# First projection from x without the norm's factor, and six reordered places between stages

### What does this kernel compute?

```python
h = rmsnorm(x, w['norm_mix'])            # x * rsqrt(mean(x*x) + eps) * g, per position
proj = h @ w['w_in']                     # z | x,B,C | dt | q | kv | 3 gates per head | q_mem | merge gates
# SSD branch:    causal conv on x,B,C; silu; dt = softplus(dt_raw + bias); chunked scan; y*silu(z); rmsnorm; @ w_ssd_o
# NSA branch:    compressed keys/values (silu(rows @ w1) @ w2, rmsnorm, rope), causal softmax attention
# memory branch: 4-head cross-attention into 256 tokens
x = x + (sum_i sigmoid(gate_i) * (branch_i @ w_i)) @ w['w_out']
u = rmsnorm(x, w['norm_ffn']) @ w['w_up']; u = causal_dwconv(u)
x = x + (silu(u[..., :D_FF]) * u[..., D_FF:]) @ w['w_down']
```

### Which lines change?

In the first stage x itself, times the norm's gain and without its factor, is split into high and low parts (`plain`), and six weight tiles are multiplied with it: the tile of step sizes and gates, which now has a weight slot and an input array of its own (`lone_ring`, `w_first`), and the first five z tiles. Their results are multiplied by the factor when VectorE takes them out of PSUM. The sum of squares is gathered on VectorE, and TensorE sums it over partitions once. The normed x is made meanwhile, for the rest. The order of tiles becomes 10 z, 12 x/B/C, then rounds of six. The remaining constants come behind the first weights, on SyncE's queue. Elsewhere: `merge_ssd` waits for the split of its input by halves; `compress_rows` copies the value rows on ScalarE and loads the table of Ln and Exp ahead; `attend_prompt` adds the causal mask by matmuls ahead of the scores' own, and for the first two pairs VectorE scales the queries and GpSimd makes the two mask tiles; `merge_nsa` casts its first two weight tiles after the small query copies.

```diff
--- before.py
+++ after.py
@@ -284,22 +284,16 @@
                                      start=start and k == 0 and wn + xn == 0, stop=stop and k == size - 1 and wn == 1)
         last.then_inc(self.used, 1)
-    def multiply_pair(self, pe, out, x, parts, ready):
-        for k in range(KC):
-            pe.wait_ge(ready, k + 1)
-            for b in range(2):
-                if k == 0:
-                    pe.wait_ge(self.low, b + 1)
-                for wn, xn in ((0, 0), (0, 1), (1, 0)):
-                    for n, part in enumerate(parts):
-                        last = pe.matmul(out(b, n), self.ring[:, b, wn, k], x[:, xn, k, part],
-                                         start=k == 0 and wn + xn == 0, stop=k == KC - 1 and wn == 1)
-                if k == KC - 1:
-                    last.then_inc(self.used, 1)
+    def multiply_chunk(self, pe, b, k, out, x, parts):
+        if k == 0:
+            pe.wait_ge(self.low, b + 1)
+        for wn, xn in ((0, 0), (0, 1), (1, 0)):
+            for n, part in enumerate(parts):
+                last = pe.matmul(out(n), self.ring[:, b, wn, k], x[:, xn, k, part],
+                                 start=k == 0 and wn + xn == 0, stop=k == KC - 1 and wn == 1)
+        if k == KC - 1:
+            last.then_inc(self.used, 1)
     def finished(self, eng, i, u):
@@ -430,14 +424,15 @@
         following.begin(block)
-def project_ssd(nc, d, c, tiles_of_c, h, zt, xbct, tails, conv_s, dt_raw, gates_raw, w, results, scratch, seg, rows_landed, masked):
-    Z_FIRST, X_FIRST, SIX = 6, 4, 6
+def project_ssd(nc, d, c, tiles_of_c, h, zt, zt_at, xbct, xbct_at, tails, conv_s, dt_raw, gates_raw, w, results, scratch, seg, rows_landed, masked):
+    Z_FIRST, X_FIRST, SIX = 10, 12, 6
+    PLAIN, LAG = 5, 4
     rounds = (XBC - X_FIRST) // 4
-    lead = 1 + Z_FIRST + X_FIRST
-    tiles_all = 1 + DI + XBC
+    lead = Z_FIRST + X_FIRST
+    tiles_all = DI + XBC
     assert Z_FIRST + 2 * rounds == DI and lead + SIX * rounds == tiles_all
...
         s = Stage(nc, ctx)
@@ -447,14 +442,22 @@
         pp = s.ps("ssd_pp", [P, 2, 2, 512])
...
         x, sq, n2 = xbct[:, 0:KC, :], acc, pad[:, :, CONV - 1:]
+        sq_sum = n2[:, 0]
+        plain = s.over("nx_plain", [P, 2, KC, COLS], F32R, xbct_at + 4 * KC * COLS)
         r = s.sb("nx_r", [P, COLS])
...
         QUARTER = KC // PIECES
+        PLAIN_EVACUATED, PLAIN_AHEAD = (2, 4, 6), (1, 4, 6)
+        lone_at = zt_at + 4 * Z_FIRST * COLS
+        lone_ring = s.over("ssd_lone_ring", [P, 2, KC, P], F32R, lone_at)
+        lone_raw = s.over("ssd_lone_raw", [P, KC, P], F32, lone_at + 8 * KC * P)
+        assert 12 * KC * P <= 4 * (DI - Z_FIRST) * COLS
+        lone_landed, lone_high, lone_low, lone_used = (s.sem("ssd_lone_" + v) for v in ("landed", "high", "low", "used"))
         steps = StepSizes(s, d, c, dt_raw, *results, scratch, total[0:2 * SSD_HEADS, 0, :], total[:, 1, :])
...
         first_landed, rest_landed = s.sem("consts_first"), s.sem("consts_rest")
-        squared, summed, logged, scaled, normed, high, low = (s.sem("nx_" + v) for v in (
-            "squared", "summed", "logged", "scaled", "normed", "high", "low"))
+        squared, gathered, summed, logged, scaled, normed, high, low, plain_high, plain_low = (s.sem("nx_" + v) for v in (
+            "squared", "gathered", "summed", "logged", "scaled", "normed", "high", "low", "plain_high", "plain_low"))
         state_landed, evacuated, convolved = s.sem("ssd_state_landed"), s.sem("ssd_evacuated"), s.sem("ssd_convolved")
...
         block = ctx.enter_context(nc.Block())
@@ -462,11 +465,13 @@
         @block.sync
...
             sp.dma_start(tiles_of_c[0][:], d["consts_first"]).then_inc(first_landed, 16)
+            sp.dma_start(lone_raw[:], d["w_first"].rearrange("a p k m -> (a p) k m")).then_inc(lone_landed, 16)
             for n in range(PIECES):
...
                 w.load_piece(sp, 0, b)
+            sp.dma_start(tiles_of_c[1][:], d["consts_rest"]).then_inc(rest_landed, 16)
             steps.load(sp)
...
             w.begun = True
@@ -482,6 +487,8 @@
         @block.gpsimd
         def _(pool):
+            pool.wait_ge(lone_high, 1)
+            pool.tensor_tensor(lone_ring[:, 1], lone_raw[:], lone_ring[:, 0].bitcast(F32), ALU.subtract).then_inc(lone_low, 1)
             w.write_low(pool)
...
             for v in range(FIRST_ROWS):
@@ -492,9 +499,9 @@
         @block.tensor
         def _(pe):
-            def tile(i, u):
+            def tile(i, u, src=h):
                 pe.wait_ge(evacuated, i * 2 + (u + 1))
-                w.multiply(pe, i, u, lambda n: pp[:, u, n, 0:HALF], h, 0, HALF_PARTS)
+                w.multiply(pe, i, u, lambda n: pp[:, u, n, 0:HALF], src, 0, HALF_PARTS)
             def some(first, stop):
                 with pe.Fori(first, stop) as i:
@@ -502,55 +509,80 @@
                         tile(i, u)
             pe.wait_ge(first_landed, 16)
-            for k in range(KC):
-                pe.wait_ge(squared, k + 1)
-                for n, part in enumerate(HALF_PARTS):
-                    mm = pe.matmul(total[:, n, 0:HALF], c["ones"][:], sq[:, k % 2, part], start=k == 0, stop=k == KC - 1)
-                mm.then_inc(summed, 1)
-            w.multiply_pair(pe, lambda b, n: pp[:, b, n, 0:HALF], h, HALF_PARTS, low)
+            def lone_chunk(k):
+                pe.wait_ge(plain_low, k + 1)
+                for wn, xn in ((0, 0), (0, 1), (1, 0)):
+                    for n, part in enumerate(HALF_PARTS):
+                        last = pe.matmul(steps.pair[:, n, 0:HALF], lone_ring[:, wn, k], plain[:, xn, k, part],
+                                         start=k == 0 and wn + xn == 0, stop=k == KC - 1 and wn == 1)
+                if k == KC - 1:
+                    last.then_inc(lone_used, 1)
+            pe.wait_ge(lone_low, 1)
+            for k in range(KC + LAG):
+                if k < KC:
+                    lone_chunk(k)
+                if k == KC - 1:
+                    pe.wait_ge(gathered, KC - 1)
+                    for n, part in enumerate(HALF_PARTS):
+                        mm = pe.matmul(total[:, n, 0:HALF], c["ones"][:], sq_sum[:, part], start=True, stop=True)
+                    mm.then_inc(summed, 1)
+                if k >= LAG:
+                    w.multiply_chunk(pe, 0, k - LAG, lambda n: pp[:, 0, n, 0:HALF], plain, HALF_PARTS)
+            for t in range(1, PLAIN):
+                tile(t // 2, t % 2, plain)
+            pe.wait_ge(low, KC)
+            tile(2, 1)
+            some(3, 4)
+            tile(4, 0)
             pe.wait_ge(rest_landed, 16)
-            some(1, 3)
             steps.pe_rows(pe)
-            some(3, 4)
+            tile(4, 1)
             steps.pe_sums(pe)
-            some(4, tiles_all // 2)
-            tile(tiles_all // 2, 0)
+            some(5, tiles_all // 2)
         @block.scalar
         def _(act):
-            act.dma_start(tiles_of_c[1][:], d["consts_rest"]).then_inc(rest_landed, 16)
             act.preload_act_table_set("natural_log_exp_and_others")
+            act.wait_ge(first_landed, 16)
+            act.wait_ge(lone_landed, 16)
+            act.copy(lone_ring[:, 0], lone_raw[:]).then_inc(lone_high, 1)
             for k in range(KC):
...
                     act.wait_ge(x_landed[k // QUARTER], 16)
-                if k >= 2:
-                    act.wait_ge(summed, k - 1)
-                act.activation(sq[:, k % 2, :], x[:, k, :], ACT.Square).then_inc(squared, 1)
-            w.write_first(act)
-            act.wait_ge(summed, KC)
-            act.wait_ge(first_landed, 16)
+                act.activation(plain[:, 0, k, :], x[:, k, :], ACT.Copy, scale=c["norm_mix"][:, k:k + 1]).then_inc(
+                    plain_high, 1)
+                if k >= 3:
+                    act.wait_ge(gathered, k - 2)
+                act.activation(sq[:, k % 2, :] if k else sq_sum, x[:, k, :], ACT.Square).then_inc(squared, 1)
+                if k == LAG:
+                    w.write_high(act, 0, 0)
+            w.write_high(act, 0, 1)
+            act.wait_ge(summed, 1)
             act.activation(halves(r[:]), total[:, :, 0:HALF], ACT.Ln, scale=1.0 / D_MODEL,
...
             for k in range(KC):
+                if k in PLAIN_AHEAD:
+                    t = PLAIN_AHEAD.index(k)
+                    w.write_ahead(act, t // 2, t % 2, False)
                 act.wait_ge(normed, k + 1)
...
             steps.act_a(act)
-            w.write_ahead(act, 0, 0, False)
-            w.finished(act, 0, 0)
-            act.copy(halves(dt_raw[:]), pp[0:SSD_HEADS, 0, :, 0:HALF])
-            act.copy(halves(gates_raw[:]), pp[GATE_ROW:GATE_ROW + 3 * HEADS, 0, :, 0:HALF]).then_inc(evacuated, 1)
+            for t in range(len(PLAIN_AHEAD), PLAIN):
+                w.write_ahead(act, t // 2, t % 2, False)
             def z_tile(i, u, n, last=False):
...
                 act.activation(halves(at(zt, n)), pp[:, u, :, 0:HALF], ACT.Silu).then_inc(evacuated, 1)
-            def x_tile(i, u, t, b, last=False):
```

(102 more changed lines are left out.)

### Where does the old version spend its time?

How to read it: one execution, slowest core, us unless ns; L and a number is a source line. 1 busy time by engine, 2 the same in 40 slices (tenths; PEclk the granted TensorE clock), 3 DMA queues, 4 the chain that set the end, 5 groups by cost and what they waited for, 6 DMA issues and landing times. The chain is left out here.

```text
span 1739.0 us, 33511 instructions
## 1 busy us (share of the span) xinstructions
PE 1634.0 (94%) x12964; PEld 1485.1 (85%) x12964; DVE 962.3 (55%) x1526; ACT 701.4 (40%) x1401; POOL 682.9 (39%) x376
## 2 busy tenths in 40 slices
PE   6999998887999999979998999999999999999999
PEld 5999996556899998546666899988799999999999
DVE  4577676997511463167773355533164688888200
ACT  4333336886511431245554324334323444444221
POOL 2334345985444333034444340012243444444443
PEclk9999998988999999979999999999999999999999
DMA  4222334552223554123003325445323222222233
GB/s 141 86 80 89 96 109 167 204 190 105 78 92 95 187 158 128 53 83 137 1 1 94 138 86 182 170 139 209 150 96 136 85 97 85 96 87 91 85 95 117
DMA packets 62845, 196.33 MB, mean 113 GB/s; under 512 B 7748, under 2 KB 20548, under 8 KB 59332
## 3 DMA queue, kind: packets, MB, share of 16 engines
q1 hardware_dynamic: 61444, 192.97, 33.2%
q10 hardware_dynamic: 1312, 2.14, 0.4%
HBM read 173.95 MB, written 22.14 MB: 113 GB/s over the span
## 5 line engine op out<-in xcount | busy, mean ns | idle before, releaser
L271 POOL TENSOR_TENSOR mm_ring<-mm_raw,mm_ring 128x1024 fp32r<-128x1024 f32 x153 | 376.1, 2459 | 689.7 <-ACT mm_ring L244 550.5
L244 ACT CAST mm_ring<-mm_raw 128x1024 fp32r<-128x1024 f32 x160 | 167.8, 1049 | 489.4 <-PE up_pp L283 229.1
L283 PE MATMUL up_pp<-h,mm_ring 128*128 128x260 f32 x2112 | 254.6, 283 | 2.6 <-DVE h L3087 2.0
L283 PEld LDWEIGHTS up_pp<-h,mm_ring 128*128 128x128 f32 x2112 | 254.0, 188 | 3.0 <-issue 3.0
L283 PE MATMUL ssd_pp<-h,ssd_ring 128*128 128x260 f32 x1872 | 227.6, 284 | 3.0 <-POOL ssd_ring L271 3.0
L283 PEld LDWEIGHTS ssd_pp<-h,ssd_ring 128*128 128x128 f32 x1872 | 227.0, 190 | 3.2 <-issue 3.2
L271 POOL TENSOR_TENSOR ssd_ring<-mixed,ssd_ring 128x1024 fp32r<-128x1024 f32 x41 | 99.4, 2425 | 166.3 <-ACT ssd_ring L244 150.4
L283 PE MATMUL up_pp<-act_t,mm_ring 128*128 128x260 f32 x1056 | 127.2, 282 | 2.6 <-POOL mm_ring L271 2.6
L283 PEld LDWEIGHTS up_pp<-act_t,mm_ring 128*128 128x128 f32 x1056 | 127.0, 188 | 2.8 <-issue 2.8
L283 PE MATMUL nq_pp<-h,mm_ring 128*128 128x260 f32 x960 | 119.9, 285 | 1.5 <-DVE nq_swapped L1410 1.5
L283 PEld LDWEIGHTS nq_pp<-h,mm_ring 128*128 128x128 f32 x960 | 117.1, 188 | 2.4 <-DVE nq_swapped L1410 1.7
(11 more groups left out here) (416 smaller groups left out, 2862.3 us busy)
## 6 DMA issues: line engine op xcount, KB each, us to landing
mm_raw<-in_w_up SPq DMA_DIRECT2D x44, 512.0 KB, 3.7
mixed<-in_w_ssd SPq DMA_DIRECT2D x41, 512.0 KB, 3.5
mem_ring<-in_mem_kv SPq DMA_DIRECT2D x16, 1024.0 KB, 5.7
mm_raw<-in_w_ssd_merge SPq DMA_DIRECT2D x24, 512.0 KB, 3.5
mm_raw<-in_w_mkv_qm SPq DMA_DIRECT2D x24, 512.0 KB, 3.6
mm_raw<-in_w_qk SPq DMA_DIRECT2D x20, 512.0 KB, 4.3
sc_seg<-cum_rows SPq DMA_DIRECT2D x16, 512.0 KB, 4.7
mixed<-in_ssd_state SPq DMA_DIRECT2D x16, 512.0 KB, 3.9
```

The costliest lines, as they stand in the source:

```text
L244: act.copy(self.ring[:, b % 2, 0], self.raw[:, b % 2]).then_inc(self.high, 1)
L271: pool.tensor_tensor(self.ring[:, u, 1], self.raw[:, u], self.ring[:, u, 0].bitcast(F32), ALU.subtract).then_inc(self.low, 1)
L283: last = pe.matmul(out(n), self.ring[:, b % 2, wn, k], x[:, xn, chunk + k, part], start=start and k == 0 and wn + xn == 0, stop=stop and k ...
```

### How fast was the old version?

| | before |
|---|---|
| median of 3 runs | 1747.71 us (1745.85 to 1749.52) |
| profiled execution, its own time | 1740.93 us |
| its span in the trace | 1739.0 us |
| TensorE busy (matmul) | 1634.0 us, 94% |
| VectorE busy | 962.3 us, 55% |
| ScalarE busy | 701.4 us, 40% |
| GpSimd busy | 682.9 us, 39% |
| mean granted TensorE clock | 0.974 |

### What was expected?

The prediction took a serial start, with TensorE idle until the normed x exists, as the bound where the change acts first. Its terms 14 + 2.9 + 2.1 + 0.7 + 0.8 = 20.5 us took 1747.7 to about 1727 us, range 1720 to 1737.

### Did it help?

Faster: a run takes 1.6% less time than it did.

| | before | after |
|---|---|---|
| median of five executions | 1747.71 us (1745.85 to 1749.52) | 1718.95 us (1717.05 to 1721.46) |
| ratio of the two | | 0.9838, 95% interval 0.9825 to 0.9852 |
| profiled execution, its own time | 1740.93 us | 1718.95 us |
| its span | 1739.0 us | 1717.1 us |
| mean granted clock in it | 0.974 | 0.977 |

The kernel became 28.8 us faster by the medians, but the two profiled executions differ by only 22.0 us. The execution of before that was profiled was quicker than any of its timed ones. Both numbers have to be explained.

A forecast was written before the change was run, and what follows sets the result against it.

The forecast's parts named there:

- the finer split in `merge_ssd`: `merge_ssd`, gated output: finer waits bring about 0.7 us, as the weights' low part is only there at 465.74 us.
- the mask's new place: Attention, `attend_prompt`: putting the causal mask's matmuls ahead of the scores' own gains nothing.
- Start: six tiles done at about 49 us instead of 63.0, a gain of 14 us.: First stage: six tiles multiplied with x before the factor is known, done near 49 us instead of 63.0; gain 14 us.
- VectorE's work on the chunks as the pace: First stage: two VectorE operations of about 0.7 us for each of eight chunks, some slowed beside GpSimd, set the pace.
- only moved: First stage: step sizes' TensorE work is only moved, and 12 x tiles in a row should keep up with 5.8 us each.
- Value rows copied by ScalarE: `compress_rows`: copying value rows on ScalarE removes most of 2.9 us; 2.9 us in the sum.
- First weight casts of `merge_nsa` later: `merge_nsa`: casting the first weights later removes most of 2.6 us, say 2.1 us.
- One table load less, queries scaled on VectorE: `compress_rows` and `attend_prompt`: one table load less and query scaling on VectorE give perhaps 0.8 us together.
- That every gain stays to the end: Whole kernel: all gains are summed in full, 20.5 us off 1747.7 us, with no term for later loss.
- The rival that would have made the kernel slower: Every round: mask matmuls first, or twelve convolutions behind late step sizes, open a stall; near 1755 us, chance of slower 0.04.
- the two small terms: `merge_ssd`'s finer waits, put at about 0.7 us, and the attention's causal mask first, put at nothing.

### Why the prediction came near the traces in its sum and missed the time

The prediction was a gain of 20.5 us, 1727 us with 1720 as the lower bound. The kernel took 1718.95 us, 28.8 us less than before. Three steps failed: the sum put the clock's difference between executions at nothing, where it was about 7 us; it gave the finer split in `merge_ssd` 0.7 us, where 3.5 us came; and it gave the mask's new place nothing, where 3.0 us came. The main cause of the measured gain is idle time of TensorE that was filled or removed, above all at the start: there TensorE began to multiply weights at 9.0 us instead of 22.7 us, and with the first stage's change alone the kernel was 12.3 us faster, with the later places alone 15.5 us (9.7 and 11.1 us at equal clock, by a fit over 83 executions). About 7 us of the whole are a second effect, a higher mean granted clock (0.976 against 0.971 over the timed executions, at 1.44 us for 0.001, by the same fit).

- *Start: six tiles done at about 49 us instead of 63.0, a gain of 14 us.* Right in size: 48.3 us. The forecast gave VectorE's work on the chunks as the pace, and its operations are seen, 0.75 us for a chunk and 2.85 us beside GpSimd. But this holds only up to 14.5 us; then TensorE waited 1.82 us for the low part of the first z tile's weights from GpSimd, and from 16.28 us it worked without a gap. The Trainium skill, in "GPSIMD Engine Reference", section "Specifications", says that GpSimd shares its SBUF interfaces with VectorE and that VectorE's instructions with two SBUF inputs contend with it; the trace agrees, as 2.85 us for such an instruction beside GpSimd and 0.75 us without shows. At most 2.3 of the 14.7 us are the clock: the first pair of tiles took 14.05 us, partly at half clock, and 11.78 us in a run where filler matmuls kept the clock up. Of the 14.7 us, 12.9 are left at the scan. One loss is a wait of 1.5 us for weights at 61.4 us: ScalarE had five silus of z tiles to catch up on (2.75 us in a row) before it cast the next weight tile. The step "only moved" for the rest of the stage was right but for this.
- *Splitting the output of the scan more finely in `merge_ssd`: 0.7 us, since GpSimd finished the low part of the weights only at 465.74 us.* Wrong, and a misreading: the wait was 3.58 us and went altogether, and the lead of TensorE's work over before grew from 12.9 to 16.4 us. The row was of the ring slot that had just become free, whose weights the *second* half of the tile needs; the first half's weights lay ready in the other slot. After the change TensorE starts the product at 450.19 us, while GpSimd's operation starts only at 450.89.
- *Value rows copied by ScalarE: most of 2.9 us, 2.9 in the sum.* Too large: 1.3 us of the wait stay, the lead grows by 2.0 us.
- *First weight casts of `merge_nsa` later: 2.1 us.* Right: the wait went from 2.6 to 0.7 us.
- *One table load less, queries scaled on VectorE: 0.8 us.* Nearly: 1.2 us, as the lead grows from 18.4 to 19.6 us there.
- *Causal mask's matmuls first: nothing.* Wrong. One of the largest blocks of scores on TensorE takes 2.20 us instead of 2.30, since the mask's matmuls begin 0.93 us after the start of the transposes where the scores' began after 1.02 us; the smaller blocks are shorter by 0.10 to 0.11 us too. Over 48 blocks, partly hidden, this is 3.0 us. With the order alone undone in the kernel after, the time was 1723.34 us, 4.4 us more, of which the trace shows 2.9 us in the attention. Why the changeover from transposes to scores costs more than the one to the mask wasn't found out.
- *That every gain stays to the end.* Not in the traces: a lead of 24.9 us at the end of the NSA branch is 21.8 us at the end. The trace of after has stretches at half clock in other places than before's: the first tile of the memory projections takes 7.40 us instead of 5.8, and the stages behind the memory branch 436.3 us (1277.2 to 1713.5) instead of 435.0 (1300.3 to 1735.3). It isn't one odd execution. The kernels with the first stage alone, with the later places alone and with the mask last again lose 3.1, 3.0 and 5.0 us over the same part of their traces, in part in waits of 1.7 to 2.1 us for weights of the second tile of the memory projections, while three kernels that have neither the new first stage nor the other later places lose 0.1 us at most. Why an earlier start costs this there stays open.
- *The rival that would have made the kernel slower, a stall in every attention round or late step sizes under twelve convolutions in a row.* Neither came.

The first of the three steps is the clock between executions, a term that was missing altogether. The sum was taken off the median of 1747.71 us, but its terms were read from an execution of 1740.93 us at a mean clock of 0.974; a second trace of the same kernel at 0.972 has the same waits and more time at half clock. In that trace the clock fell behind the 3.6 us wait in `merge_ssd` and the products took 2.4 us longer; in the first it didn't. In five traces that have this wait the clock fell behind it in two, and in three traces without it in none. A wait that is removed thus seems to take with it the chance of a slow stretch behind it. At the start the fall (0.51 between 22 and 28 us, 1.2 GHz) was in both traces of before and is gone after. With filler matmuls in the idle time of the old kernel that fall came behind the next wait instead (0.55 from 41 to 44 us); that kernel was 2.1 us faster by the medians (ratio 0.9985, 0.9969 to 1.0002) at a mean clock of 0.974 against 0.971. How the 7 us are shared among the waits that went isn't shown. The Trainium skill, in "TensorE: Matmul & The Clock Gate", section "What's actually happening", has the low clock as the default that activity releases, and the activity's watching not aligned to the kernel's start, so that one kernel differs from run to run; the two traces of before agree, as 0.62 and 1.00 in the same stretch behind the same wait show.

So the 20.5 us of the prediction lie near the 22.0 us between the two profiled executions partly by luck: two terms were 2.8 and 3.0 us too small, two were about 1 us too large (the start by the scan, the value rows), and the trace of after gives 3.1 us back. They also lie near the 20.6 us at equal clock, but that is not the same quantity, as the start's 14 us had up to 2.3 us of clock in them. The range went up to a gain of 27.7 us and had no term for the clock; even with the two small terms right the sum, 20.5 + 2.8 + 3.0 = 26.3 us, would have been below the measured 28.8.

### What carries over to other kernels?

Take the terms from the trace, but check whether the profiled execution is a typical one: here it was 6.8 us quicker than the median, and a wait of a few microseconds in TensorE could be worth more than its length, as the clock fell behind it in some executions. An experiment that keeps the clock up in one place has to be looked at behind the next wait too: here the fall came there instead, and of 2.3 us won in the pair of tiles 1.5 us were lost in the next four. When a ring of weights has two slots, find out which slot a row belongs to before you call it the next bound. A small constant between groups of matmuls counts when it stands in every block: 0.09 us was 3 us in the end.

### What did the runs show of the hardware?

- The order of three groups of matmuls with the same work changes their time: transposes, scores, mask takes 2.30 us, transposes, mask, scores 2.20 us (the largest blocks; the others differ by 0.10 to 0.11 us too).
- The spread of one kernel's timed executions (1741.53 to 1752.61 us over 23) follows the mean granted clock (0.975 to 0.967). Over 83 executions of seven kernels 0.001 of it is 1.44 us, with 1.4 us of scatter.
- Behind one and the same wait of 3.6 us the granted clock stayed at 1.00 in three traces and fell in two, to a mean of 0.62 in the 9 us around it.
- The kernel with the mask first alone had a mean clock of 0.9698 over 12 executions, before 0.9713 over 44, a difference of 0.0015 +- 0.0013 (95%), while the kernel after has 0.976 with the mask first or last. Whether the order touches the clock in the old kernel or this is chance stays open.
